# A first weight group of four blocks, the second chunk's same blocks next, and spare products between block rows

## The edit

The first slab of w_in is cut in two: 512 columns (q and ga) and then 384 (gp). The first group has four blocks instead of seven. The transposes of chunk 1 now all follow the group. After them come q and ga of chunk 1, and then gp of chunk 0 and of chunk 1; ScalarE's order follows. Behind every block row of the first group TensorE computes eight spare products of 128x128 by 128x128 into a bank that nobody reads. The loads of pool_w and the others that wait for slabs wait for the same columns as before.

```diff
-SLABS = [(1920, DIN), (1152, 1920), (0, 1152)]
+SLABS = [(2304, DIN), (1920, 2304), (1152, 1920), (0, 1152)]
-FIRST = ["gp0", "gp1", "gp2", "q0", "q1", "ga0", "ga1"]
+FIRST = ["q0", "q1", "ga0", "ga1"]
@@ def stages(nch):
-    order = [("params",), ("T", 0), ("first",), ("t", 1, 2), ("t", 1, 3)]
-    order += blocks("gp", 3, 1) + blocks("q", 2, 1)
-    order += blocks("ga", 2, 1) + [("foldT",), ("in", "gc0", 0), ("fold",), ("in", "gc1", 0)] + blocks("xp", 3, 0)
+    order = [("params",), ("T", 0), ("first",), ("t", 1, 0), ("t", 1, 1), ("t", 1, 2), ("t", 1, 3)]
+    order += blocks("q", 2, 1) + blocks("ga", 2, 1)
+    order += blocks("gp", 3, 0) + blocks("gp", 3, 1) + [("foldT",), ("in", "gc0", 0), ("fold",), ("in", "gc1", 0)] + blocks("xp", 3, 0)
@@ def psum_plan(nch):
             for name in FIRST:
                 take(("in", name, 0))
-            take(("t", 1, 0), 2)
-            at[0] = (at[0] + 7) % 8
-            take(("t", 1, 1), 2)
@@ def first_blocks():
                 bs = [PL[("in", name, 0)][0] for name in FIRST]
+                spare = take(("t", 1, 0))
                 for kb in range(KB):
                     e.wait_ge(s_win[0][kb], 16)
                     if kb % 2 == 0:
                         read_out(("t", 0, kb // 2))
-                    if kb >= KB - 2:
-                        transposes(1, kb - (KB - 2))
...
+                    for _ in range(8):
+                        e.matmul(ps[:, spare, 0:128], lhsT=ident_b[:], rhs=ident_b[:], start=True, stop=True)
@@ def inproj(name, c):
-                    if name == "gp0" and c == 1 and kb % 2 == 0:
+                    if name == "q0" and c == 1 and kb % 2 == 0:
                         read_out(("t", c, kb // 2))
+                    if name == "gp0" and c == 0:
+                        e.wait_ge(s_win[1][kb], 16)
...
@@ scalar
             for c in range(2):
-                for j in range(3):
-                    gate("gp%d" % j, c)
                 for p in range(2):
                     query(c, p)
                 gate("ga0", c)
                 gate("ga1", c)
+            for c in range(2):
+                for j in range(3):
+                    gate("gp%d" % j, c)
@@ sync
-            e.wait_ge(s_win[0][KB - 2], 16)
+            e.wait_ge(s_win[1][KB - 2], 16)
             e.wait_ge(s_hb, 8)
...
-            e.wait_ge(s_win[1][3], 16)
+            e.wait_ge(s_win[2][3], 16)
...
-            e.wait_ge(s_win[2][5], 16)
+            e.wait_ge(s_win[3][5], 16)
```

More of the change, by code:

```diff
@@ L240, in build_nc @@
         s_xr = [sem("xres_loaded%d" % i) for i in range(4)]
-        s_win = [[sem("win_%d_%d" % (n, kb)) for kb in range(KB)] for n in range(3)]
+        s_win = [[sem("win_%d_%d" % (n, kb)) for kb in range(KB)] for n in range(4)]
         s_mem = [sem("mem_loaded%d" % i) for i in range(2)]
@@ L356, in inproj @@
                     if name == "xc0" and c == 0:
-                        e.wait_ge(s_win[2][kb], 16)
+                        e.wait_ge(s_win[3][kb], 16)
                     ins = e.matmul(ps[:, b, :], lhsT=weights(name, kb), rhs=xT[c % 2][:, kb, :],
@@ L366, in fold_transposes @@
                         if g == 0:
-                            e.wait_ge(s_win[1][kb], 16)
+                            e.wait_ge(s_win[2][kb], 16)
                         o = COL["xp"] + 96 * g
@@ L1040, in _ @@
             for n, (a, z) in enumerate(SLABS):
-                if n == 2:
+                if n == 3:
                     e.dma_start(out=E[:], in_=wkv_d.rearrange("(kb p) c -> p kb c", p=128)).then_inc(s_wkv, 16)
```

## What the kernel has to compute

```python
h = rmsnorm(x, pre_w)
proj = h @ w_in                       # 1024 -> 2816
xc, bg, cg, gc, xp, gp, q, ga = split(proj)   # 384 x 6, 256 x 2
y_conv = bg * short_conv_causal(cg * xc, conv_w)
y_pool = multiscale_pool(xp, pool_w, pool_scale)     # windows 2, 4, 8, 16
y_att  = memory_attention(q, rmsnorm(mem, mem_norm_w), w_kv)
y = concat([y_conv * silu(gc), y_pool * silu(gp), y_att * silu(ga)]) @ w_out
return x + rmsnorm(y, post_w)
```

## Baseline

| | us |
|---|---|
| median of 3 executions (lowest, highest) | 477.05 (476.6, 477.59) |
| the profiled execution's own time | 476.96 |
| its span on the slowest core (all cores) | 475.4 (473.4 to 475.4) |
| TensorE busy | 456.9 (96%) |
| VectorE busy | 332.6 (70%) |
| ScalarE busy | 259.3 (55%) |
| share of TensorE in the chain that ended last | 93% |
| share of DMA in it | 4% |

### Profiler output for the unedited kernel

The page is one execution under the profiler, slowest core; times in us unless marked ns, Lnnn a source line. Parts: engine busy times, 40 slices in busy tenths (PEclk is TensorE's granted clock), DMA queues, the critical chain, the costliest instruction groups (busy, mean ns, idle before and its releaser), DMA issues.

```text
span 475.4 us, 8272 instructions; the slowest of 8 cores (473.4 to 475.4 us)
## 1 busy us (share of the span) xinstructions
PE 456.9 (96%) x2413; PEld 210.4 (44%) x2413; DVE 332.6 (70%) x501; ACT 259.3 (55%) x513; POOL 34.8 (7%) x84
## 2 busy tenths in 40 slices
PE   2799999999999999999999999999999999999994
PEld 2544655444444444444444444444444444444442
DVE  3521388898888389854898468963998558852886
ACT  5544696665643665465554655456643733446343
POOL 4910010010000000000001000000001000000000
PEclk9989999999999999999999999999999999999999
DMA  7999999748118911981248511891139021511124
GB/s 219 228 159 207 164 189 235 223 78 233 45 45 201 320 56 66 201 265 45 90 106 239 187 45 45 168 311 53 71 85 224 21 90 44 153 69 46 44 90 177
DMA packets 44989, 65.86 MB, mean 139 GB/s; under 512 B 27801, under 2 KB 30994, under 8 KB 44946
## 3 DMA queue, kind: packets, MB, share of 16 engines
q1 hardware_dynamic: 39680, 56.40, 39.9%
q0 software_dynamic: 5216, 8.91, 12.3%
q10 hardware_dynamic: 50, 0.01, 0.0%
HBM read 51.16 MB, written 16.78 MB: 143 GB/s over the span
## 4 chain that ended last, share of the span: by engine, by line
PE 93%; DMA 4%; issue 0%; DVE 0%; DVEq 0%; ACT 0%; POOL 0%; ACTq 0%; POOLq 0%
PE ps_all L358 62%; PE ps_all L463 23%; DMA w_in_sb<-w_in 3%; PE ps_all L342 2%; PE ps_all L425 2%; PE ps_all L446 1%; DMA xin<-x 1%; PE ps_all L435 1%; PE ps_all L472 1%; PE ps_all L381 0%; PE ps_all L369 0%; PE ps_all L405 0%; PE ps_all L413 0%; DVE xT L816 0%; PE ps_all L319 0%
## 5 line engine op out<-in xcount | busy, mean ns | idle before, releaser
L358 PE MATMUL ps_all<-xT,w_in_sb 128*128 128x512 bf16 x1352 | 299.2, 379 | 0.2 <-DVE xT L816 0.2
L358 PEld LDWEIGHTS ps_all<-xT,w_in_sb 128*128 128x128 bf16 x1352 | 131.0, 99 | 162.4 <-issue 11.1
L463 PE MATMUL ps_all<-w_out_sb,YT 128*128 128x512 bf16 x496 | 111.5, 379 | 0.0
L924 DVE SCALAR_TENSOR_TENSOR tpost<-ps_all,rstd_y,postw_bc 128x1024 f32<-128x1024 f32 x28 | 35.9, 1282 | 61.9 <-ACT rstd_y L537 61.8
L463 PEld LDWEIGHTS ps_all<-w_out_sb,YT 128*128 128x128 bf16 x496 | 48.5, 98 | 58.5 <-issue 0.2
L529 ACT ACTIVATE junk<-ps_all 128x1024 bf16<-128x1024 f32 (+1 forms) x33 | 32.8, 993 | 59.8 <-PE ps_all L463 59.1
L863 DVE SCALAR_TENSOR_TENSOR sB<-sA,wcol 128x525 f32<-128x525 f32 (+1 forms) x48 | 36.5, 760 | 5.0
L929 DVE TENSOR_TENSOR xr<-tpost,xr 128x1024 f32<-128x1024 f32 x28 | 34.3, 1225 | 7.4 <-DVE tpost L924 5.0
L524 ACT ACTIVATE E<-ps_all 128x512 bf16<-128x512 f32 x64 | 33.1, 613 | 10.0 <-PE ps_all L425 10.0
L529 ACT ACTIVATE junk<-xin 128x1024 bf16<-128x1024 f32 x28 | 29.5, 1054 | 3.7 <-DMA xin<-x 2.4
L606 ACT ACTIVATE ta<-U,pcol 128x512 f32<-128x512 f32 x24 | 16.4, 713 | 26.4 <-DVE U L882 26.4
(11 more groups left out here) (98 smaller groups left out, 360.8 us busy)
## 6 DMA issues: line engine op xcount, KB each, us to landing
xr<-x SPq DMA_DIRECT2D x32, 512.0 KB, 12.1
xin<-x SPq DMA_DIRECT2D x28, 512.0 KB, 8.4
out<-xr SPq DMA_DIRECT2D x28, 512.0 KB, 2.7
w_in_sb<-w_in POOLq DMA_DIRECT2D x8, 288.0 KB, 41.4
w_in_sb<-w_in POOLq DMA_DIRECT2D x8, 224.0 KB, 16.9
w_in_sb<-w_in POOLq DMA_DIRECT2D x8, 192.0 KB, 22.6
out<-xin SPq DMA_DIRECT2D x3, 512.0 KB, 2.6
E<-w_kv POOLq DMA_DIRECT2D x1, 1024.0 KB, 36.2
```

The lines of the kernel that those rows point to most:

```text
L358: ins = e.matmul(ps[:, b, :], lhsT=weights(name, kb), rhs=xT[c % 2][:, kb, :], start=(kb == 0), stop=(kb == KB - 1))
L463: ins = e.matmul(ps[:, b + half, :], lhsT=YT[c % 2][:, kb, i * 128:(i + 1) * 128], rhs=w_out_sb[:, kb, half * 512:(half + 1) * 512], start ...
L924: e.scalar_tensor_tensor(out=tpost[:].rearrange("p (a f) -> p a f", a=2), in0=ps[:, b:b + 2, :], scalar=rstd_y[:, i:i + 1], in1=postw_bc[: ...
```

## A guess before measuring

Bound by w_in's arrival, then TensorE, until 48.41 us. TensorE leaves the group at 28.4 us; transposes 1.8, q0 2.6 and products 15.8 give 48.6 us; competition with x adds about 1 us: 478.0 us, range 475.3 to 480.7.

## Timing with the edit

Run time went up by 0.55%.

| | us |
|---|---|
| before, median (4 executions beside the changed kernel) | 476.88 (476.6 to 477.59) |
| after, median of 4 | 479.33 (478.82 to 480.83) |
| ratio, 95% interval | 1.0055 (1.004 to 1.0071) |
| the profiled execution after, its span on the slowest core | 479.17, 477.6 |

The kernel is slower by 2.45 us, or 2.6 us by the ratio. The forecast was 478.0 us.

A forecast was written before the change was run, and what follows sets the result against it.

The forecast's parts named there:

- The change is decided before the folding starts, and nothing later gives it back: Before 48.41 us: later waits are not on the regrouped transfers, so whatever is won or lost by then should reach the end.
- A row of the narrower slab lands after a time in proportion to its bytes: First group: a row has 4/7 of the bytes; fifth at about 22.8 us, eighth at 25.8, TensorE leaves at about 28.4.
- about 1 us added for rows that compete with x: First group: early rows compete with x and probably land later than their bytes say, adding about 1 us.
- Eight spare products are 0.5 us a row, 1.4 us with the four products: TensorE in the first group: four products 0.88 us and eight spare ones 0.5 us, together 1.4 us a row.
- The fall of the clock is removed, 1.8 us: First group: 28 products take 7.89 us against 6.1, 1.8 us lost; removing this is paid for by spare products and transposes.
- The transposes no longer hide: After the group: second x's 32 transposes take 1.8 us, then q0 is held to about 2.6 us by VectorE's eight copies.

## Looking back

### Why the prediction had the direction and less than half of the size

The change costs 2.45 us (476.88 to 479.33). The main cause is that it adds work to TensorE's path between the landing of w_in's third block row and the folding of pool_w into w_in, and gets little for it. On the slowest core 48 spare products take 2.7 us there, six products that are no longer done ahead 1.3 us, and a wait for VectorE's copies 0.7 us more. The clock that no longer falls gives back 1.8 us, and the earlier row 0.45. The forecast was 478.0 us, with a range of 475.3 to 480.7: slower, by about 1 us. Point by point:

- **The change is decided before the folding starts, and nothing later gives it back.** Right: the folding started at 50.92 us in the changed trace and at 48.41 us before, 2.51 us later.
- **A row of the narrower slab lands after a time in proportion to its bytes; the fifth at 22.8 us, the eighth at 25.8 us, so that TensorE leaves the first group of blocks at 28.4 us, with about 1 us added for rows that compete with x.** The competition was foreseen and its size missed. This step failed in size: on the slowest core the third row came at 22.84 us, where the wider one had come at 23.29 (15.5 us after the first row was asked for, and 16.4 us before), and TensorE left the group at 30.86 us. The 1 us that the forecast added for later rows should have been 2.5 us. On the eight cores of that execution the third row's products started at 19.7 to 22.8 us, 21.2 on average (before 22.2 to 23.3, 22.9 on average); by its bytes the third row would have come before 19.5 us, when the second wide one had. So rows came somewhat sooner, and far less so than by their bytes. Part of what the smaller row saves went to second x, the tiles of x's second chunk: its last tile was ready for ScalarE at 23.17 us and not at 24.28 us, though the first x had come 0.5 us later, and averaged over the eight cores at 22.5 and not at 24.4 us. With second x held back until the slab was there, all eight rows had landed by 19.0 us. So rows of w_in and tiles of x shared the DMA engines, and it wasn't bytes of w_in alone that set when a row came. The Trainium skill, "DMA: Bandwidth & Descriptors", section "Queues, rings and completion order", says that each engine takes turns between the queues at the granularity of a packet. The traces fit that: a row keeps its packets when it gets narrower (the queue moved 8.91 MB in 5216 packets before and 8.92 MB in 6368 with eight rows more, 144 for a row), so that it would wait for as many turns beside x; that this is why it gained so little was not tried by itself. As rows came little sooner and carried four products instead of seven, 8 products and not 14 were done on the slowest core ahead of the third one: 6 x 0.216 = 1.3 us more for later. On average over the cores it was 10 and not 16.6 ahead of the last wait for a row. The group alone, with neither spare products nor late transposes, measured 1.0015 (1.0001 to 1.0029), 0.7 us slower.
- **Eight spare products are 0.5 us a row, 1.4 us with the four products.** Nearly right: 0.45 and 0.86 us, 1.31 us. From the third row on TensorE no longer waited on the slowest core (on four of the eight it waited once more, for the fourth), so 48 of the 64 lay on the path, 2.7 us.
- **The fall of the clock is removed, 1.8 us, and the spare products that lie on the path use this up.** Right on the slowest core: with them the kernel was no faster. But the 1.8 us were read from a core whose clock fell, as it did on two of eight; in that execution the other six had nothing to win. The changed trace has a granted clock of 1.00 from 22 to 26 us, where 0.75 was granted before. Without the spare products the clock fell to 0.50, the level of 1.2 GHz, behind waits of 1.34 and 1.97 us for the third and the fourth row, and the kernel took a ratio of 1.0047 (1.003 to 1.0064), only 0.4 us less; with the transposes at their old place the difference was 0.8 us. On the slowest core the excess is within the noise in either case. Averaged over all cores it isn't: with the transposes at their old place the spare products made the mean span 1.3 us longer (474.99 to 476.26, standard errors 0.2 and 0.1), since they cost every core their time and save only some the clock. Behind the first two rows alone, where TensorE waits anyway, they gave 1.0026 (1.001 to 1.0042).
- **The transposes no longer hide, and q0, the first block behind them, is held to 2.6 us by VectorE's copies.** Right: from the group's end to the folding the forecast had 20.2 us and the trace has 20.06. With two of the four groups of transposes back inside the rows the kernel took 1.1 us less, 1.0032 (1.0016 to 1.0048), and the mean span of the cores was 0.5 us shorter.

Step by step from the kernel before, by the ratios: 0.7 us the smaller group, 0.8 us the spare products, 1.1 us the late transposes. They add up to the 2.6 us by the way they are taken, which is no evidence for any of them, and each is no more than the width of its interval. What carries them is that each has its own pieces in the traces (1.3 us of products left for later; 2.7 us of spare work less 1.8 us of clock; 0.7 us of waiting for the copies) and that the mean spans of the cores point the same way, with 0.5, 1.3 and 0.5 us. How the 0.7 us of the group divide between the products left for later and the later clock wasn't tried, nor was the new order of the blocks by itself.

### What to carry to other kernels

A transfer that shares its engines with another one need not come sooner in proportion when it is made smaller; before a first group is cut down, look for what will take the freed time, and count the products that can be done ahead of the first wait. Spare products that keep the clock up are free only while the engine waits anyway; behind rows that have already landed they are ordinary work. A loss read from the slowest core is a loss of that core: look at the others before counting on what its cure brings. A producer whose results a second engine has to copy should be placed so that the copying runs beside other work.

### What the runs showed of the hardware

- The time of the slowest of eight cores hides what each core gained. Averaged over the executions, the lowest mean clock among the eight cores was 0.9905 without spare products (4 executions) and 0.9950 with them (4), 0.0045 x 477 = 2.1 us, against 2.7 us of spare work; spans of the cores without them went from 474.2 to 477.7 us in one execution, and with them from 475.7 to 477.6. The clock falls on some cores and not on others in the same program: from 22 to 26 us it was below 1.00 on two of eight before, on none with the change, on five without the spare products, and on four with spare products behind two rows only (one execution each).
- Products of 128 columns started every 56 ns (0.45 us for 8) and of 512 columns every 215 ns (0.86 us for 4). The Trainium skill, "TensorE: Matmul & The Clock Gate", section "Part 1: The HAM clock gate (the "warmup" mystery)", gives 55.6 and 215.7 ns from start to start for the warm array, and the trace agrees.
- In the changed kernel a wait of 1.73 us for the third row, with spare products ahead of it, left the clock at 1.00; without spare products waits of 1.34 and 1.97 us brought it to 0.50 from 22 to 26 us. Waits of 0.71 and 1.38 us, with spare products behind the first two rows only, brought it to 0.77 there. In the kernel before one core kept 1.00 through a wait of 2.33 us for the third row, and another fell to 0.62 with one of 2.29. Idleness alone doesn't tell whether it falls.
